# Hybrid decoder layer on 8 cores: the first group in an order of its own, with the first rotary partner made by a permutation matmul

**Profile.** One profiled execution on the slowest core, in us unless ns is written; L12 is line 12 of the kernel. 1 busy time (PEld: TensorE's weight loads), 2 busy tenths in 40 slices (PEclk: granted clock), 3 DMA queues, 4 the chain that ended last, 5 costly groups with the idle time before them and its releaser, 6 DMA issues.

```text
span 749.7 us, 16453 instructions; the slowest of 8 cores (745.0 to 749.7 us)
## 1 busy us (share of the span) xinstructions
PE 688.5 (92%) x6320; PEld 549.6 (73%) x6320; DVE 419.2 (56%) x682; ACT 273.6 (36%) x419; POOL 197.2 (26%) x200
## 2 busy tenths in 40 slices
PE   0728799999999999999999999999999999999993
PEld 0516588888888888876978858678587785877961
DVE  4545657676768675654544475264644645544453
ACT  2232343434343434245422453414533236322321
POOL 3024202222222221230151422405215042160420
PEclk9969899999999999999999999999999999999998
DMA  8999923338733233299983113121040220402113
GB/s 198 196 185 248 182 72 86 106 92 181 166 97 92 73 96 97 75 188 171 183 177 74 34 52 100 43 85 56 30 128 15 57 72 15 127 15 81 48 46 137
DMA packets 33195, 78.29 MB, mean 104 GB/s; under 512 B 4475, under 2 KB 7163, under 8 KB 33118
## 3 DMA queue, kind: packets, MB, share of 16 engines
q1 hardware_dynamic: 22142, 55.54, 24.3%
q0 software_dynamic: 10976, 21.69, 18.6%
HBM read 71.91 MB, written 17.56 MB: 119 GB/s over the span
## 4 chain that ended last, share of the span: by engine, by line
PE 82%; DVE 6%; issue 4%; DMA 3%; ACT 1%; POOL 1%; SPq 1%; DVEq 0%; POOLq 0%; ACTq 0%
PE bigB L260 28%; PE bigA L260 27%; PE bigA L270 7%; PE bigB L270 6%; PE ps L311 2%; DMA r<-r 2%; PE pk L323 2%; PE tp L334 1%; DMA ws<-pos 1%; PE ps L464 1%; PE pk L478 1%; PE tp L487 1%; PE ps L466 1%; PE tp L278 1%; DVE r L694 1%
## 5 line engine op out<-in xcount | busy, mean ns | idle before, releaser
L260 PE MATMUL bigB<-hR,ws 128*128 128x256 bf16 x1568 | 184.0, 277 | 0.1
L260 PE MATMUL bigA<-hR,ws 128*128 128x256 bf16 x1504 | 176.0, 276 | 4.7 <-DMA ws<-w_units 3.1
L260 PEld LDWEIGHTS bigB<-hR,ws 128*128 128x128 bf16 x1568 | 153.9, 99 | 22.5 <-issue 2.4
L260 PEld LDWEIGHTS bigA<-hR,ws 128*128 128x128 bf16 x1504 | 147.5, 99 | 26.4 <-issue 6.7
L1085 ACT ACTIVATE ra<-ps 128x1024 bf16<-128x1024 f32 x60 | 61.4, 1023 | 80.6 <-PE ps L311 80.6
L1320 POOL TENSOR_TENSOR ra<-r 128x256 bf16<-128x256 f32 x64 | 49.2, 797 | 150.0 <-DMA r<-r 150.0
L260 PE MATMUL bigA<-GR,ws 128*128 128x256 bf16 x544 | 62.2, 273 | 2.7 <-DVE r L794 1.0
L260 PEld LDWEIGHTS bigA<-GR,ws 128*128 128x128 bf16 x544 | 52.6, 98 | 10.0 <-issue 3.9
L260 PE MATMUL bigB<-GR,ws 128*128 128x256 bf16 x480 | 54.8, 272 | 0.9 <-DVE r L794 0.6
L260 PEld LDWEIGHTS bigB<-GR,ws 128*128 128x128 bf16 x480 | 46.6, 98 | 7.0 <-issue 1.4
L1351 POOL TENSOR_TENSOR wkv<-cs,ys 128x1024 bf16<-128x1024 f32 x15 | 32.7, 2178 | 68.7 <-DVE cs L857 68.7
(11 more groups left out here) (170 smaller groups left out, 1026.3 us busy)
## 6 DMA issues: line engine op xcount, KB each, us to landing
ws<-w_units POOLq DMA_DIRECT2D x18, 1024.0 KB, 17.7
x<-x SPq DMA_DIRECT2D x27, 512.0 KB, 4.3
r<-r SPq DMA_DIRECT2D x64, 128.0 KB, 2.3
out<-x SPq DMA_DIRECT2D x15, 512.0 KB, 4.4
hscr<-hR SPq DMA_DIRECT2D x8, 512.0 KB, 2.8
yscr<-ys SPq DMA_DIRECT2D x16, 256.0 KB, 2.8
hR<-hscr SPq DMA_DIRECT2D x8, 512.0 KB, 3.9
ys<-yscr SPq DMA_DIRECT2D x16, 256.0 KB, 2.7
```

Source lines behind the costliest of these rows:

```text
L260: m = e.matmul(p[:, c * 256:(c + 1) * 256], lhsT=w[:, k, c * 128:(c + 1) * 128], rhs=src[:, k, :], start=(k == 0), stop=(k == 7))
```

**Starting point.**

- median of 3 runs: 748.61 us (747.74 to 749.77)
- profiled execution, its own time: 751.25 us
- span of its slowest core (core 7): 749.7 us
- TensorE busy: 688.5 us, 92%
- VectorE, ScalarE, GpSimd busy: 419.2, 273.6, 197.2 us

**Computes.**

```python
h = rms_norm(x, norm_w)                       # x: 2048 x 1024 per core
a_q, a_k, a_v, a_gate, b_q, b_k, b_v, b_gate, b_low, m_a, m_b = split(h @ w_in)
q, k = rope(a_q), rope(a_k)                   # 16 query heads, 2 key heads, head size 64
# rope: [x1 * cos - x2 * sin, x2 * cos + x1 * sin] for the halves x1, x2 of a head
o_a = sliding_window_attention(q, k, v, sinks) * silu(a_gate)      # window 128
y_a = o_a @ w_a_proj
o_b = rms_norm(gated_linear_attention(b_q, b_k, b_v, log_a)) * silu(b_gate)
y_b = o_b @ w_b_proj
x = x + (sigmoid(m_a) * y_a + sigmoid(m_b) * y_b) @ w_out
return rms_norm(x, final_norm_w)
```

**Change tried.** The partner of the first query unit and the first key is made on TensorE: a float32 matmul with a permutation matrix (swap_f, built on GpSimd) writes the swapped rows to PSUM, and VectorE adds them to RQA and RKA. Scores(0) comes before Q(1) on TensorE. The first group's dense units come in another order, one slot later in part. VectorE normalises the first blocks ahead of the angle arithmetic; the first mask comes ahead of rope of Q(1). The second half's tables move from ahead of the slots to slots four to six. Loads of weights are issued in another order, and the stores of h and of the tables are issued later. The core of the diff:

```diff
-            o += [("Q", 2), ("KV", 1), ("GA", 0), ("Q", 3), ("MA", 0), ("GA", 1), ("MA", 1)]
+            o += [("Q", 2), ("GA", 0), ("KV", 1), ("GA", 1), ("MA", 0), ("Q", 3), ("MA", 1)]
...
+        swap_f = F0[:, 512:640]
...
-                if q == 0:
-                    e.wait_ge(s["a_hT"], 2)
+                if q in (0, 2):
+                    e.wait_ge(s["a_hT"], q + 2)
...
+            def swap_first():
+
+                e.wait_ge(s["v_rqB"], 1)
+                for j in range(2):
+                    m = e.matmul(ps67[:, 512 * j:512 * j + 512], lhsT=swap_f, rhs=RQB[:, 2 * j:2 * j + 2, :], start=True, stop=True)
+                m.then_inc(s["p_swap"], 1)
+                e.wait_ge(s["v_rkB"], 1)
+                e.matmul(pk4[:, 0:256], lhsT=swap_f, rhs=RKB, start=True, stop=True).then_inc(s["p_swap"], 1)
+
             hT(0)
             hT(1)
             Q(0)
             KV(0)
             hT(2)
+            swap_first()
+            scores(0)
             Q(1)
             hT(3)
-            scores(0)
...
             var(0)
-            angles_a(0)
             e.wait_ge(s["dnw"], 16)
             h(0)
             var(1)
             h(1)
+            angles_a(0)
             angles_b(0)
-            angles_a(1)
             var(2)
             h(2)
             rope_q(0)
             kv(0)
+            e.wait_ge(s["p_swap"], 1)
+            e.wait_ge(s["v_rqA"], 1)
+            e.tensor_tensor(out=TQ[:, 0:4, :], in0=ps67[:].rearrange("p (c t) -> p c t", c=4), in1=RQA, op=ALU.add
+                            ).then_inc(s["g_T"], 1)
+            e.wait_ge(s["p_swap"], 2)
+            e.wait_ge(s["v_kv"], 1)
+            e.tensor_tensor(out=KT[:, 0:256], in0=pk4[:, 0:256], in1=RKA, op=ALU.add).then_inc(s["g_K"], 1)
             var(3)
             h(3)
-            angles_b(1)
-            rope_q(1)
             e.wait_ge(s["g_set"], 2)
             e.wait_ge(s["a_sinkexp"], 1)
             mask(0)
+            rope_q(1)
...
+                    if k == 4:
+                        angles_a(1)
+                    elif k == 5:
+                        angles_b(1)
...
+                    if k == 6:
+                        e.wait_ge(s["v_tab"], 22)
+                        e.activation(out=tt[1], in_=tt[3], func=AF.Sin)
+                        e.activation(out=tt[0], in_=tt[3], func=AF.Sin, scale=-1.0)
+                        e.activation(out=tt[5], in_=tt[4], func=AF.Sin).then_inc(s["a_tab"], 1)
...
             wload("ga", 0)
             rs(2)
+            wload("ga", 1)
+            rs(3)
             wload("ma", 0)
-            rot_q(0)
-            rs(3)
-            rot_k(0)
-            wload("ga", 1)
             rot_q(1)
             wload("ma", 1)
...
             x_load(2)
+            x_load(3)
+            swap_q(1)
             e.dma_start(out=pos_in[1].bitcast(I32), in_=pos[1]).then_inc(s["dpos1"], 16)
-            x_load(3)
-            swap_q(0)
-            swap_k(0)
             x_load(4)
-            swap_q(1)
             x_load(5)
-            h_store(0)
-            e.wait_ge(s["a_tab"], 3)
-            for i, k in enumerate((5, 1, 0)):
-                e.dma_start(out=tabs[i], in_=tt[k]).then_inc(s["dtab"], 16)
             for g in range(NG):
                 last = g == NG - 1
                 if 2 * g + 6 < NBLK:
                     x_load(2 * g + 6)
-                if g + 1 < NG:
-                    h_store(g + 1)
+                if g == 2:
+                    h_store(0)
+                if g >= 2:
+                    h_store(g - 1)
...
                     swap_q(2 * g + 2)
                     swap_k(g + 1)
+                    if g == 0:
+                        e.wait_ge(s["a_tab"], 3)
+                        for i, k in enumerate((5, 1, 0)):
+                            e.dma_start(out=tabs[i], in_=tt[k]).then_inc(s["dtab"], 16)
```

More of the change, by code:

```diff
@@ L32 @@
     "dys0 dys1 dyl0 dyl1 dxb0 dxb1 dst0 dst1 "
-    "p_hT p_Q p_KV p_GA p_MA p_YA p_sc p_pv p_oT p_LOW p_GK p_QE p_KE p_V p_GB p_MB p_YB p_OUT "
+    "p_hT p_swap p_Q p_KV p_GA p_MA p_YA p_sc p_pv p_oT p_LOW p_GK p_QE p_KE p_V p_GB p_MB p_YB p_OUT "
     "p_att p_kT p_o p_inc p_ob "
@@ L509, in tensor_program @@
                             GA(2 * g)
-                        else:
-                            Q(2)
                     elif sl == 1:
@@ L517, in tensor_program @@
                         else:
-                            KV(1)
+                            Q(2)
                         if last:
@@ L535, in tensor_program @@
                         else:
-                            Q(3)
+                            KV(1)
                     elif sl == 4:
                         oT(g, 1)
[L539 to L542, removed]
+                        GA(2 * g + 1)
                         if 0 < g < NG - 1:
@@ L552, in tensor_program @@
                         else:
-                            GA(1)
+                            MA(0)
                         if last:
@@ L559, in tensor_program @@
                             MA(2 * g + 1)
-                        elif g > 0:
+                        else:
                             Q(2 * g + 3)
@@ L691, in rope_q @@
                     e.wait_ge(s["a_tab"], 2)
-                if q > 0:
-                    e.wait_ge(s["dsw"], 64 * q)
+                if q == 1:
+                    e.wait_ge(s["p_swap"], 1)
+                elif q > 1:
+                    e.wait_ge(s["dsw"], 64 * (q - 1))
                 e.tensor_tensor(out=RQB, in0=p, in1=sin, op=ALU.mult).then_inc(s["v_rqB"], 1)
@@ L701, in kv @@
                 e.wait_ge(s["p_KV"], g + 1)
-                if g > 0:
-                    e.wait_ge(s["dswk"], 64 * g)
+                if g == 1:
+                    e.wait_ge(s["p_swap"], 2)
+                elif g > 1:
+                    e.wait_ge(s["dswk"], 64 * (g - 1))
                 e.tensor_tensor(out=RKB, in0=p[:, 0:256], in1=CS[:, g % 2, 1, :], op=ALU.mult).then_inc(s["v_rkB"], 1)
@@ L944, in vector_program @@
                             silu_a(2 * g)
-                        else:
-                            rope_q(2)
                     elif sl == 2:
@@ L950, in vector_program @@
                         else:
-                            kv(1)
+                            rope_q(2)
                     elif sl == 3:
@@ L955, in vector_program @@
                     elif sl == 4:
-                        if 0 < g < NG - 1:
+                        if g == 0:
+                            kv(1)
+                        elif not last:
                             rope_q(2 * g + 2)
                     elif sl == 5:
[L959 to L962, removed]
+                        silu_a(2 * g + 1)
                         if 0 < g < NG - 1:
@@ L967, in vector_program @@
                             y_a(2 * g - 1)
-                        else:
-                            silu_a(1)
                     elif sl == 7:
@@ L1203, in scalar_program @@
             hT(2)
[L1204 to L1208, removed]
             e.activation(out=sinkexp[:], in_=sink_cols, func=AF.Exp).then_inc(s["a_sinkexp"], 1)
@@ L1216, in scalar_program @@
                         exp(k + 1)
+                    if k == 6:
[3 more added lines that the diff above has]
+                        e.activation(out=tt[5], in_=tt[4], func=AF.Sin).then_inc(s["a_tab"], 1)
                     if sl == 0:
-                        if g > 0:
+                        if g == 0:
+                            hT(3)
+                        else:
                             tanh_ga(2 * g)
@@ L1237, in scalar_program @@
                     elif sl == 4:
[L1238 to L1241, removed]
+                        tanh_ga(2 * g + 1)
                         if last:
@@ L1251, in scalar_program @@
                         if g == 0:
-                            tanh_ga(1)
+                            tanh_ma(0)
                         if last:
@@ L1315, in rot_q @@
                 e.wait_ge(s["v_rqA"], q + 1)
-                e.wait_ge(s["dsw"], 64 * (q + 1))
+                e.wait_ge(s["dsw"], 64 * q)
                 if g > 0:
@@ L1324, in rot_k @@
                 e.wait_ge(s["v_kv"], g + 1)
-                e.wait_ge(s["dswk"], 64 * (g + 1))
+                e.wait_ge(s["dswk"], 64 * g)
                 e.tensor_tensor(out=KT[:, g * 256:(g + 1) * 256], in0=RKA, in1=RKS, op=ALU.add).then_inc(s["g_K"], 1)
@@ L1370, in gpsimd_program @@
             e.tensor_copy(out=ident[:], in_=ident_f)
+            for b in range(2):
+                e.tensor_copy(out=swap_f.rearrange("p (a b c) -> p a b c", a=2, b=2)[:, :, b, :],
+                              in_=ident_f.rearrange("p (a b c) -> p a b c", a=2, b=2)[:, :, 1 - b, :])
             for r in range(2):
@@ L1574, in sync_program @@
                     e.dma_start(out=fnw_bc[:], in_=fnorm_w.partition_broadcast(128)).then_inc(s["dlate"], 16)
+            h_store(NG - 1)
             h_reload(3)
```

**Estimate beforehand.** The end was taken to be set by when TensorE's first group comes through. Minus 8, 6, 2 and 3, plus 4, sum to minus 15: 734 us, 8 times in 10 between 726 and 743; faster 0.88, same 0.05, slower 0.07.

**Outcome.** New time over old: 0.9869, so faster.

The changed kernel takes 738.95 us (738.77 to 739.20) against 748.83 us (747.74 to 749.77) of the kernel before in the same comparison: ratio 0.9869, interval 0.9852 to 0.9886, 9.9 us less.

A forecast was written before the change was run, and what follows sets the result against it.

The forecast's parts named there:

- TensorE is without a break from GA(2) on, and what is won before it reaches the end: TensorE works unbroken from about 96 us to near the end; every microsecond won before its first group comes through reaches the end.
- The matmul takes away the first trip, minus 8: First rotary partner trip and GpSimd sum, 11.4 us, become three matmuls and two VectorE sums, about 3 us: minus 8.
- The second trip, minus 6: Second rotary partner trip no longer holds VectorE ahead of the early masks: minus 6 of 9.5 us; Q(1) still awaits weights.
- The second angles in the late slots, plus 4: Second half's angles, about 6.5 us of VectorE, now in slots four and five beside rope and gates: cost 4 us.
- The stall of 15 us: Second angles, Sin tables and DMA swap stall late slots by 15 us; time stays 749 to 752 (same 0.05, slower 0.07).
- Normalised x early, minus 2 at the start: At the start, normalised x comes ahead of five angle operations: minus 2 us.
- Less slow clock, minus 3: Fewer TensorE gaps spare slow-clock time, dense units of 6.10 and 5.32 us against 3.66 later: minus 3 us.
- The moved stores of h: Stores moved out of the crowded DMA stretch only help; no size given.

**Why the forecast time held, and why its reasons held only in part.**

The forecast was 734 us, 15 us less than the 749 us of the kernel before; the largest terms of its sum were the two DMA round trips of the rotary partner, minus 8 and minus 6. The kernel took 738.95 us, 9.9 us less than before. The main cause is the first group's new order of units and slots (GA(1), MA(0) and Q(3) in slots four to six, so that slot six, which had no unit, has one). The sum had no term for it: alone it gave 4.0 us, and with the old order put back into the change 7.6 us were lost. The matmul adds to it but is worth nothing without it. That the time still came out near the forecast is in part luck: of the 15 us, 14 were counted for the two trips. The first gave 2.7 us in the full change, the second none that shows, and the order, which was not counted, made up for much of the rest.

Q(2) is the third unit of the first group, GA(2) the first unit of the second group:

| kernel | ratio to before | Q(2) starts, us | GA(2) starts, us | between |
|---|---|---|---|---|
| before | 1 | 52.3 | 92.8 | 40.5 |
| matmul alone | 1.0031 | 45.1 | 92.1 | 47.0 |
| new slots alone | 0.9947 | 55.7 | 88.8 | 33.2 |
| matmul and new slots | 0.9891 | 48.1 | 83.3 | 35.2 |
| the change | 0.9869 | 41.2 | 81.5 | 40.3 |
| the change with the swap by DMA | 0.9905 | 47.8 | 84.7 | 36.9 |
| the change with the old slots | 0.9970 | 39.6 | 88.7 | 49.1 |
| the change with the second tables first | 0.9866 | 49.0 | 81.7 | 32.6 |

(Starts are means of the cores in the profiled execution. In the new slots Q(2) stands one slot later, so its starts compare only between kernels with the same slots.)

- **TensorE is without a break from GA(2) on, and what is won before it reaches the end.** Right: GA(2) starts 11.3 us earlier, the mean span is 10.9 us shorter. In all eleven profiled kernels the mean span is 653.5 to 654.9 us longer than the start of GA(2).
- **The matmul takes away the first trip, minus 8.** This is the step that failed: 11.4 us of DMA trip and GpSimd sum were to become 3 us, and the difference was booked whole at the end. The trip did go (the matmuls and sums took 3.7 us, from 27.92 to 31.58 us), and Q(2) started 7.2 us earlier with the matmul alone. But that kernel took 0.31% more than before (interval 0.20 to 0.41%); its profiled execution, the fastest of its kind, shows GA(2) 0.7 us early, and why the others were slower than before isn't shown. With the swap by DMA put back into the full change, and the first scores behind Q(1) again, Q(2) started 6.6 us later and only 0.36% was lost. With the matmul alone MA(0) was still 5.6 us early and GA(1) only 1.3 us: the next swap was issued at 52.87 instead of 61.09 us, behind other transfers, and landed at 73.5 instead of 71.5 us, and GA(1) waited 7.06 us for the rope behind it. The start of Q(2) was not what set GA(2); the last row of the table, with Q(2) 7.9 us later and GA(2) 0.2 us, says the same. In the new slots the same matmul gives 0.56% (0.9947 to 0.9891).
- **The units' order had no term.** Alone the new one gave 4.0 us; put back into the change, the old order cost 7.6 us, of which up to 3.1 us can lie in five angle operations that then stand ahead of the rope of Q(3). The kernel before shows what the new order removes. Slot six had no unit behind its product; so tanh and gate of GA(1), norm and mask stood one after another in front of slot seven's product, and MA(1), after that gap, ran at a lower clock (0.86 and 0.80 granted from 80 to 100 us). Timeline before: ScalarE's tanh, VectorE's gate and mask, then TensorE:

```profile
83.60 1.02 ACT L1094 ACTIVATE F<-bigA 128x1024 f32<-128x1024 f32 x1 [1.56 <-PE bigA L260]
...
84.72 1.22 DVE L744 SCALAR_TENSOR_TENSOR GR<-F,bigA 128x1024 bf16<-128x1024 f32 x1 [3.86 <-ACT F L1094]
...
87.28 0.68 DVE L717 TENSOR_TENSOR ra<-ra,maskF 128x1024 bf16<-128x1024 bf16 x1
...
88.11 0.60 PE L323 MATMUL pk<-ra 128*128 128x65 bf16 x8 [3.89 <-DVE ra L717]
...
89.19 6.04 PE L260 MATMUL bigB<-hR,ws 128*128 128x256 bf16 x32
```

  That is 3.89 us of wait and 2.4 us of slower MA(1) (6.04 against 3.66). They come back in large part wherever the old slots stand: the matmul alone waits 3.68 us there and MA(1) takes 5.33 us, the change with the old slots 3.68 and 5.64 us. With the new slots alone MA(1) takes 3.67 us in the mean of the cores, against 5.83 before. The new slots put MA(0) and Q(3) behind GA(1), and move the rope of Q(3) from slot five to slot seven, where the swap of Q(2) has landed. How the 4 to 7.6 us divide between the filled slot and the later rope was not tried.
- **The second trip, minus 6.** The swap of Q(1) was no longer to hold VectorE ahead of the early masks. It still did: VectorE waited 4.67 us for it ahead of a mask, TensorE 6.68 us for that mask, and all its waits for masks together are 13.0 us against 14.0 before. Part of the 6.68 us was not the trip's: ScalarE's square of block 4 waited for a load of x that took 11.4 us and held the exponential behind it. With the square one slot later the wait was 2.15 us and the kernel took 737.2 us. Timeline after:

```profile
46.34 1.23 DVE L702 TENSOR_TENSOR r<-bigB,cs 128x1024 f32<-128x1024 f32 x1 [4.67 <-DMA r<-r]
...
51.94 1.06 ACT L1081 ACTIVATE r<-x 128x1024 bf16<-128x1024 f32 x1 [10.80 <-DMA x<-x]
```

- **The second angles in the late slots, plus 4.** Right in place and about in size: without them the kernel took 735.9 us, 3.1 us less (0.5% by the ratios). The stall of 15 us that was feared there did not come; TensorE waited 0.67 and 2.19 us in slots six and seven. But moving the angles gained nothing that could be seen either: with the tables back ahead of the first mask the kernel took 739.4 us.
- **Normalised x early, minus 2 at the start.** It did not come: the first transpose moved up from 16.22 to 8.69 us, the second from 18.50 to 12.85 us, but then Q(0) waited 6.2 us for its weights. On the slowest cores it started at 20.06 instead of 20.78 us, in the mean of the cores at 20.8 instead of 20.5 us.
- **Less slow clock, minus 3.** About right: units slowed to 5 us and more before were Q(0), Q(1), Q(2) and MA(1) (6.10, 5.32, 5.11, 6.04), after only Q(0) and MA(1) (5.81, 5.24), against 3.66 at full clock. In the mean of the cores the units from Q(0) to GA(2) took 4.1 us less in all; how much of that the end saw was not measured apart.
- **The base.** The terms were read from an execution of 751.25 us, 2.4 us over the median of before, on its slowest core, where GA(2) started at 95.96 us against 92.8 us in the mean. So the difference of the two profiled executions, 12.3 us, is more than the change is worth.

The moved stores of h were meant to help; with them early again GA(2) started 2.4 us later, but the ratio was 0.988 (0.9847 to 0.9912), which does not tell it from the change. Matmul and new slots together stand at 0.9891 (0.9871 to 0.9912) and the whole change at 0.9869 (0.9852 to 0.9886), so what the rest adds is also not clear of the noise.

**What to carry to other kernels.**

A wait taken off the head of a chain is worth only what the next point lets through at which engines wait for one another: follow the earlier start to the next transfer and the next in-order wait before its microseconds are booked. Where transfers share full queues, an earlier issue need not land earlier; give the wait for it a place late in the order instead. A slot without a matmul unit shows every serial step of its other engines: look for those first, and check a sum read from one profiled execution against the median and the mean of the cores.

**What the runs showed of the hardware.**

A float32 matmul of 512 columns through the permutation takes 0.97 us at a granted clock of 1.00 (two in 1.94 us, four records), one of 256 columns 0.59 us; a bfloat16 one of 256 columns takes about 0.11 us (3.66 us for 32).

VectorE slows while GpSimd adds. In the changed kernel, core 0, 30 to 330 us, the 11 masks of 128 x 1024 that ran beside a GpSimd sum of the partner for more than 0.1 us took 0.72 to 1.27 us, the 47 others 0.68 or 0.69 us; a conversion beside such a sum took 0.94 instead of 0.43 us, and the four sums 3.40 instead of 2.77 us. The Trainium skill, page "SBUF — State Buffer", section "SBUF: two separate sides", says that a VectorE operation with two inputs in SBUF and a GpSimd operation that reads SBUF, as the mask and the sum do, share a pair of ports that whichever starts first holds for the whole instruction, while the other is blocked; the trace agrees that the two hold each other up, and by how much is told by the times above. Timeline after, GpSimd's sum of the partner and VectorE beside it:

```profile
60.61 3.40 POOL L1333 TENSOR_TENSOR ra<-r 128x256 bf16<-128x256 f32 x4 [4.98 <-DMA r<-r]
...
61.48 1.08 DVE L727 TENSOR_TENSOR ra<-ra,maskF 128x1024 bf16<-128x1024 bf16 x1
62.49 0.94 DVE L654 CAST ws<-ws 128x512 f32<-128x512 int32 x1
```
